# Gathering the two expert tables of a PEER layer as one table of 16 KB rows, into six buffers of two rows

## The chip, the cores and the metric

The kernel runs on the 8 NeuronCores of one Trainium2 chip, without exchange between them. Each core reads all weights that it needs and makes the result of 32 of the 256 tokens. The metric is the device time in microseconds of the slowest core, the median of several runs; lower is better.

## The reference

One encoder block for 256 tokens of width 2048, in float32: a conditioned RMSNorm, one wide projection, differential attention beside a gated scan (HGRN2), an output projection, and then the part that matters here, a mixture of small experts (PEER). Per token, 8 heads pick the best 16 of 16,384 experts each; an expert is a row `u[e]` and a row `v[e]` of 2048 float32 (8 KB each).

```python
e = (jnp.take_along_axis(i1, ci // PEER_TOPK, axis=-1) * PEER_N_KEYS
     + jnp.take_along_axis(i2, ci % PEER_TOPK, axis=-1))
g = jax.nn.softmax(sc, axis=-1)
...
us = jnp.take(u, et, axis=0)
a = jax.nn.gelu(jnp.einsum('td,tkd->tk', xt, us), approximate=False) * gt
vs = jnp.take(v, et, axis=0)
return jnp.einsum('tk,tkd->td', a, vs)
...
x = x + gate2[:, None, :] * _peer(h2, ...)
return _rmsnorm(x, final_norm_g)
```

## The kernel before

**Streaming.** For the first 750 us the kernel streams weights. SyncE loads 240 chunks of 1 MB (128 partitions of 8 KB) into `ring`, ten slots of 1 MB; a slot is loaded again when TensorE or VectorE has used it up. The last 16 chunks are `w_query`, the projection that scores the experts, in four slabs WQ to WQ+3. The first two slabs give the scores of heads 0 to 3, the last two those of heads 4 to 7 (`expert_scores(b)`, b = 0 and 1).

**Partitions and pairs.** In the expert stage a partition stands for one of 32 tokens and one of 4 heads. With two halves of heads and 16 experts each there are `PAIRS` = 32 pairs of a u row and a v row per partition. `route(b)` on VectorE turns the scores of half b into 16 expert numbers `eidx[:, b, :]` (some 27 small instructions), and `gates(b)` makes their softmax weights. An indirect DMA on GpSimd then gathers, for one pair, 128 rows of u or of v, one for each partition: 1 MB.

**Buffers before.** The gathers go to `N_SLOTS` = 13 buffers of one row: three of their own (`rows`, `EXTRA` = 3) and the ten ring slots, in the order in which the weights leave them. The list `order` sets the order of the gathers: four u, then four u and four v in turn by groups of `GROUP` = 4, the v of a group one group behind its u. Gather n waits (`freed`) for the operation that used the buffer 13 gathers ahead of it: for a u row that is the dot product on VectorE (`u_dotted`), for a v row the matmul on TensorE (`v_used`).

**The work on a pair.** VectorE takes the dot product of the u row with h2 (`tensor_tensor_reduce`, L1308, 128x2048) into `dots`. When the four dots of a group are there, ScalarE takes their gelu (L629), VectorE multiplies by the gates and spreads the result to `fa`, the left side of a matmul (`weights(g)`, L1290 and L1293), and TensorE adds fa times the v row to one PSUM bank (L950, four column blocks a pair). After four dots VectorE turns to `route(1)` and `gates(1)`; the remaining order is in the loop below. After the last pair a short tail adds the residual, normalizes and stores.

Of the kernel before, what the change touches and what calls it, by code (L numbers as in the profile page):

```python
# [32 lines left out]
P = 128  # L33
# [21 lines left out]
GROUP = 4  # L55
# [29 lines left out]
def layer(nc, a, out):  # L85
# [18 lines left out]
    with ctx:  # L104
# [73 lines left out]
        ef = place("ef", [P, TOPK])  # L178
        cg = place("cg", [P, TOPK])
# [140 lines left out]
        order = []  # L320
        for g in range(groups + 1):
            if g < groups:
                order += [("u", GROUP * g + n) for n in range(GROUP)]
            if g:
                order += [("v", GROUP * (g - 1) + n) for n in range(GROUP)]
        gather_at = {key: n for n, key in enumerate(order)}
        N_SLOTS = len(slots)

        last_chunk = {c % RING: c for c in range(len(chunks))}
        slot_of = list(range(EXTRA)) + [EXTRA + r for r in sorted(last_chunk, key=lambda r: last_chunk[r])]  # L330

        def gathered(eng, n):
            eng.wait_ge(S(f"rows_in{n % N_SLOTS}"), 16 * (n // N_SLOTS + 1))

        def freed(eng, n):

            table, pair = order[n]
            eng.wait_ge(S("u_dotted" if table == "u" else "v_used"), pair + 1)
# [19 lines left out]
        def _(pool):  # L358
# [40 lines left out]
            for n, (table, pair) in enumerate(order):  # L399
                if EXTRA <= n < N_SLOTS:  # L400

                    used_up(pool, last_chunk[slot_of[n] - EXTRA])
                if n >= N_SLOTS:
                    freed(pool, n - N_SLOTS)
                b, k = divmod(pair, TOPK)
                if k == 0 and table == "u":
                    pool.wait_ge(S("eidx_ready"), b + 1)
                pool.indirect_dma_start(out=slots[slot_of[n % N_SLOTS]], out_offset=None, in_=a[table],  # L408
                                        in_offset=bass.IndirectOffsetOnAxis(ap=eidx[:, b, k:k + 1], axis=0))\
                    .then_inc(S(f"rows_in{n % N_SLOTS}"), 16)  # L410

# [225 lines left out]
        def _(pe):  # L637
# [306 lines left out]
            for pair in range(PAIRS):  # L944
                n = gather_at["v", pair]
                if pair % GROUP == 0:
                    pe.wait_ge(S("fa_ready"), pair // GROUP + 1)
                gathered(pe, n)
                for g in range(NG):
                    mm = pe.matmul(ps[2][OWN * g:OWN * g + OWN, :], fa[:, (pair // GROUP) % 2, pair % GROUP, :],  # L950
                                   slots[slot_of[n % N_SLOTS]][:, W * g:W * g + W], start=(pair == 0), stop=(pair == PAIRS - 1),
# [451 lines left out]
```

## Time and profile before

| | |
|---|---|
| median of 3 runs | 970.64 us (969.21 to 972.45) |
| the profiled execution | 967.7 us, of which the span on its slowest core (core 2) is 965.8 us |
| spans of the 8 cores | 961.2 to 965.8 us |
| busy on the page's core: TensorE, VectorE, ScalarE, GpSimd | 64%, 38%, 10%, 8% |
| bytes moved per core | 322.70 MB |
| mean DMA rate over the span | 334 GB/s |

The span runs from the first to the last instruction of a core; 1.9 us of the execution's time lie outside it. The DMA share is the mean busy share of a core's 16 DMA engines, and it stands near its full value over nearly the whole span, whereas no compute engine does. Releasers in the views of time are what ended an engine's idle time.

### The profile page before, as it was taken

Reading aid. Unit: us, or ns where it says so; the run is one execution under the profiler, and the core shown is the slowest. Engines: PE = TensorE matmul, PEld = TensorE weight load, DVE = VectorE, ACT = ScalarE, POOL = GpSimd, SP = SyncE. Lnnn points to the kernel's source line nnn. Section 1 sums busy time; section 2 is a strip of 40 time slices with the busy share of each in tenths; the row PEclk is TensorE's granted clock in tenths of the full one; section 3 lists DMA queues with packets and bytes.
Section 4 is the critical chain, followed back from the end, with each engine's and each line's share of the span. In section 5 each row is a group of like instructions: output and inputs, shape, how many; then the busy total and the mean of one; then the engine's idle time right before and its main releaser. Section 6 shows DMA issues by size and latency. Waiting matters only on the chain.

```text
span 965.0 us, 6168 instructions; the slowest of 8 cores (961.2 to 965.8 us)
## 1 busy us (share of the span) xinstructions
PE 614.3 (64%) x2482; PEld 252.5 (26%) x2482; DVE 369.3 (38%) x396; ACT 100.5 (10%) x178; POOL 81.8 (8%) x85
## 2 busy tenths in 40 slices
PE   2220297778887888789878979877667823323325
PEld 1120232223432343234323335332123300000000
DVE  2769664344344334333433111000021473343341
ACT  1100020001110001000102232110021110000000
POOL 2000000000000000000000000000000673233300
PEclk9655588999899899998989978586556655555555
DMA  9999999999999999999999999999999899999995
GB/s 290 346 349 341 333 347 344 337 341 344 343 335 344 345 338 340 344 346 337 341 343 342 340 337 342 339 338 344 342 336 338 273 343 345 347 324 344 344 333 199
DMA packets 44390, 322.70 MB, mean 334 GB/s; under 512 B 4933, under 2 KB 5062, under 8 KB 5194
## 3 DMA queue, kind: packets, MB, share of 16 engines
q1 hardware_dynamic: 34856, 253.00, 76.8%
q0 software_dynamic: 9216, 67.11, 20.5%
q10 hardware_dynamic: 290, 2.20, 0.7%
q8 instruction: 19, 0.31, 0.2%
q14 instruction: 9, 0.07, 0.0%
HBM read 322.03 MB, written 0.26 MB: 334 GB/s over the span
## 4 chain that ended last, share of the span: by engine, by line
DMA 70%; PE 19%; DVE 6%; issue 2%; POOL 2%; SPq 1%; ACT 0%; POOLq 0%; DVEq 0%
PE ps L650 12%; DMA ring<-v_dram,eidx 10%; DMA ring<-w_v_dram 9%; DMA ring<-w_i_dram 8%; DMA ring<-u_dram,eidx 8%; DMA ring<-w_out_dram 7%; DMA ring<-w_ada_dram 6%; DMA ring<-w_maj_dram 6%; DMA ring<-w_gb_dram 5%; DVE acc L980 4%; DMA ring<-w_brb_dram 3%; DMA ring<-w_query_dram 3%; DMA ring<-w_min_dram 3%; PE ps L664 3%; DMA ring<-w_k_dram 3%; PE ps L688 2%
## 5 line engine op out<-in xcount | busy, mean ns | idle before, releaser
L650 PE MATMUL ps<-ring,hT 128*128 128x512 f32 x576 | 290.5, 662 | 74.6 <-DMA ring<-w_i_dram 18.0
L980 DVE SCALAR_TENSOR_TENSOR acc<-ring,cs,acc 128x2048 f32<-128x2048 f32 x90 | 212.3, 2359 | 218.9 <-DMA ring<-w_ada_dram 216.6
L650 PEld LDWEIGHTS ps<-ring,hT 128*128 128x128 f32 x576 | 118.2, 211 | 235.9 <-issue 146.6
L950 PE MATMUL ps<-ring,fa 128*32 128x512 f32 x224 | 54.2, 1060 | 107.3 <-DMA ring<-v_dram,eidx 92.9
L688 PE MATMUL ps<-ones,acc 128*128 128x1 f32 x160 | 25.2, 291 | 77.1 <-DVE acc L980 77.1
L1308 DVE CUSTOM_DVE_ANT_0 ring<-ring,h2rep 128x2048 f32<-128x2048 f32 x21 | 48.0, 2291 | 56.1 <-DMA ring<-u_dram,eidx 56.1
L664 PE MATMUL ps<-ring,hT 128*32 128x512 f32 x448 | 62.7, 644 | 10.2 <-DMA ring<-w_gb_dram 10.1
L950 PEld LDWEIGHTS ps<-ring,fa 128*32 128x32 f32 x224 | 5.9, 141 | 155.6 <-issue 95.4
L688 PEld LDWEIGHTS ps<-ones,acc 128*128 128x128 f32 x160 | 24.7, 248 | 80.1 <-DVE acc L980 77.5
L680 PEld LDWEIGHTS ps<-consts,ps_sb 128*128 128x128 f32 x224 | 37.7, 255 | 28.9 <-issue 28.8
L680 PE MATMUL ps<-consts,ps_sb 128*128 128x32 f32 x224 | 40.9, 336 | 2.7 <-ACT qpT L601 1.6
L393 POOL TENSOR_SCALAR oml<-lb 128x2048 f32<-128x2048 f32 x1 | 1.9, 1897 | 450.8 <-ACT lb L525 450.8
L408 POOL DMA_INDIRECT ring<-v_dram,eidx x28 | 35.5, 1267 | 45.7 <-DVE dots L1308 31.0
L664 PE MATMUL ps<-ring,yT 128*32 128x512 f32 x128 | 29.4, 1022 | 15.7 <-DMA ring<-w_out_dram 15.7
L1308 DVE CUSTOM_DVE_ANT_0 rows<-rows,h2rep 128x2048 f32<-128x2048 f32 x11 | 25.2, 2295 | 23.7 <-DMA rows<-u_dram,eidx 23.6
L450 ACT ACTIVATE ps_sb<-ps 128x512 f32<-128x512 f32 x28 | 16.8, 599 | 128.0 <-PE ps L664 128.0
L664 PE MATMUL ps<-ring,h2T 128*32 128x512 f32 x128 | 19.8, 739 | 10.1 <-DMA ring<-w_query_dram 7.8
L408 POOL DMA_INDIRECT ring<-u_dram,eidx x21 | 21.8, 1037 | 25.6 <-PE ps L950 19.2
L664 PEld LDWEIGHTS ps<-ring,hT 128*32 128x32 f32 x448 | 9.8, 112 | 52.9 <-issue 30.1
L408 POOL DMA_INDIRECT rows<-u_dram,eidx x11 | 10.5, 957 | 135.9 <-DVE eidx L1274 124.5
L1214 DVE TENSOR_TENSOR x1T<-ps,ada 128x128 f32<-128x128 f32 x4 | 1.2, 291 | 50.2 <-PE ps L680 50.2
L950 PE MATMUL ps<-rows,fa 128*32 128x512 f32 x32 | 7.7, 1058 | 16.8 <-DMA rows<-v_dram,eidx 16.8
(249 smaller groups left out, 342.9 us busy)
## 6 DMA issues: line engine op xcount, KB each, us to landing
ring<-w_ada_dram SPq DMA_DIRECT2D x96, 1024.0 KB, 27.1
ring<-w_ga_dram SPq DMA_DIRECT2D x16, 1024.0 KB, 23.8
ring<-w_gb_dram SPq DMA_DIRECT2D x16, 1024.0 KB, 27.7
ring<-w_out_dram SPq DMA_DIRECT2D x16, 1024.0 KB, 31.3
ring<-w_query_dram SPq DMA_DIRECT2D x16, 1024.0 KB, 28.7
ring<-w_k_dram SPq DMA_DIRECT2D x8, 1024.0 KB, 25.6
ring<-w_q_dram SPq DMA_DIRECT2D x8, 1024.0 KB, 23.4
ring<-w_v_dram SPq DMA_DIRECT2D x8, 1024.0 KB, 27.5
```

What stands on the lines that cost most here:

```text
L393: pool.tensor_scalar(oml[:, :, :], lb[:, :, :], -1.0, 1.0, ALU.mult, ALU.add).then_inc(S("oml_ready"), 1)
L408: pool.indirect_dma_start(out=slots[slot_of[n % N_SLOTS]], out_offset=None, in_=a[table], in_offset=bass.IndirectOffsetOnAxis(ap=eidx[:, b ...
L450: act.activation(dst, ps[2 + i % 2][:, :], ACT.Copy).then_inc(S("own_read"), 1)
L650: mm = pe.matmul(ps[t][:, :], hT[:, 4 * j + k, P * t:P * t + P], ring[:, c % RING, k, :], start=(j == 0 and k == 0), stop=(j == 3 and k == 3))
L664: mm = pe.matmul(ps[2 + i % 2][OWN * k:OWN * k + OWN, :], lhs[:, 4 * j + k, 0:OWN], ring[:, c % RING, k, :], start=(j == 0), stop=(j == la ...
L680: mm = pe.matmul(folded[:, OWN * n:OWN * n + OWN], src[:, P * n:P * n + P], fold, start=True, stop=True)
L688: mm = pe.matmul(ps[7][:, KT * s + k:KT * s + k + 1], acc[:, s % 2, P * k:P * k + P], ones[:, 0:1], start=True, stop=True)
L950: mm = pe.matmul(ps[2][OWN * g:OWN * g + OWN, :], fa[:, (pair // GROUP) % 2, pair % GROUP, :], slots[slot_of[n % N_SLOTS]][:, W * g:W * g ...
L980: ins = dve.scalar_tensor_tensor(d, w, cs[:, k:k + 1], d, ALU.mult, ALU.add)
L1214: dve.tensor_tensor(x1T[:, at, :], folded3, ada[:, GATE1, at].unsqueeze(2).broadcast_to([P, 4, OWN]), ALU.mult)\
L1308: dve.tensor_tensor_reduce(rows, rows, h2rep[:, :], 1.0, 0.0, ALU.mult, ALU.add, dots[:, pair_n:pair_n + 1])\
```

## The change

The host lays the tables side by side, `uv[e] = (u[e], v[e])`, 16 KB a row. One gather of 2 MB now brings both rows of a pair. The thirteen buffers of one row become six of two rows: one of its own (`EXTRA` = 1), and the ring as five double slots, each of which needs both of its chunks used up. A buffer comes free only when TensorE has used the v row (`v_used`). `GROUP` falls from 4 to 2, so gelu and `weights` run sixteen times instead of eight, and `weights(g)` follows the dots of its own group at once. The last two pairs (`LATE` = 2) are still gathered as single rows, both u rows first and then both v rows, from the same table seen as 8 KB rows at numbers 2e and 2e+1 (`elate`).

```diff
-GROUP = 4
+GROUP = 2
+LATE = 2
...
-        while top[0] + 4 * D <= after_first:
-            slots.append(place(f"rows{len(slots)}", [P, D])[:, :])
+        while top[0] + 4 * 2 * D <= after_first:
+            slots.append(place(f"rows{len(slots)}", [P, 2 * D])[:, :])
         EXTRA = len(slots)
-        slots += [ring[:, n, :, :].rearrange("p a b -> p (a b)") for n in range(RING)]
+        slots += [ring[:, 2 * n:2 * n + 2, :, :].rearrange("p c a b -> p (c a b)") for n in range(RING // 2)]
...
+            def buffer_free(pair):
+                if EXTRA <= pair < N_SLOTS:
+                    last = last_chunk[slot_of[pair] - EXTRA]
+                    used_up(pool, last - 1)
+                    used_up(pool, last)
+                if pair >= N_SLOTS:
+                    pool.wait_ge(S("v_used"), pair - N_SLOTS + 1)
+
+            for pair in range(WHOLE):
+                buffer_free(pair)
...
+            pool.wait_ge(S("late_ready"), 2)
+            single = a["uv"].rearrange("e (t d) -> (e t) d", t=2)
+            for half in range(2):
+                for m in range(LATE):
+                    if half == 0:
+                        buffer_free(WHOLE + m)
+                    pool.indirect_dma_start(out=rows_of(WHOLE + m, half), out_offset=None, in_=single,
+                                            in_offset=bass.IndirectOffsetOnAxis(ap=elate[:, half, m:m + 1], axis=0))\
+                        .then_inc(S(f"late_in{half}{m}"), 16)
...
             for pair_n in range(PAIRS):
                 if pair_n == GROUP:
                     route(1)
+                    step("late_f", dve.tensor_scalar(elf[:, 0, :], ef[:, TOPK - LATE:TOPK], 2.0, None, ALU.mult))
+                    step("late_f", dve.tensor_scalar(elf[:, 1, :], elf[:, 0, :], 1.0, None, ALU.add))
+                    for half in range(2):
+                        dve.tensor_copy(elate[:, half, :], elf[:, half, :]).then_inc(S("late_ready"), 1)
                     gates(1)
-                n = gather_at["u", pair_n]
-                gathered(dve, n)
+                    weights(0)
+                gathered(dve, pair_n, 0)
...
-                if k == 1 and g:
-                    weights(g - 1)
-            weights(groups - 1)
+                if pair_n % GROUP == GROUP - 1 and pair_n >= GROUP:
+                    weights(pair_n // GROUP)
```

GpSimd's queue from the first gather on, in the kernel before (a number behind x counts equal rows):

```order
L408 DMA rows_118<-u_dram,eidx 128x2048
L408 DMA rows_119<-u_dram,eidx 128x2048
L408 DMA rows_120<-u_dram,eidx 128x2048
L408 DMA ring<-u_dram,eidx 128x2048 x5
L408 DMA ring<-v_dram,eidx 128x2048 x4
```

And in the changed kernel, the last whole pairs and the four late gathers:

```order
L413 DMA rows_120<-uv_dram,eidx 128x4096
L413 DMA ring<-uv_dram,eidx 128x4096 x5
L422 DMA rows_120<-uv_dram,elate 128x2048
L422 DMA ring<-uv_dram,elate 128x2048
L422 DMA rows_120<-uv_dram,elate 128x2048
L422 DMA ring<-uv_dram,elate 128x2048
```

The two rows with 128x4096 stand five times in the queue, one behind the other, and of these only the last time is shown; 64 gathers of 1 MB have become 30 of 2 MB and 4 of 1 MB.

VectorE's queue around the end of `route(1)` in the kernel before: the rows from the last routing step to the first `weights`.

```order
L1274 CAST eidx<-ef 128x16
L1279 RECIPROCAL rt<-rt 128x1
L1280 TENSOR_SCALAR gate<-cg,rt 128x16
L1308 ISA ring,dots<-ring,h2rep 128x2048
L1308 ISA dots 128x1
L1308 ISA ring,dots<-ring,h2rep 128x2048
L1308 ISA dots 128x1
L1290 TENSOR_TENSOR av<-gel,gate 128x4
L1293 TENSOR_TENSOR fa<-consts,av 128x128
```

The same place in the changed kernel:

```order
L1287 CAST eidx<-ef 128x16
L1312 TENSOR_SCALAR elf<-ef 128x2
L1313 TENSOR_SCALAR elf<-elf 128x2
L1315 CAST elate<-elf 128x2 x2
L1292 RECIPROCAL rt<-rt 128x1
L1293 TENSOR_SCALAR gate<-cg,rt 128x16
L1303 TENSOR_TENSOR av<-gel,gate 128x2
L1306 TENSOR_TENSOR fa<-consts,av 128x64
L1324 ISA ring,dots<-ring,h2rep 128x2048
L1324 ISA dots 128x1
```

Four small instructions have come in, and the first `weights` stands ahead of the next dot instead of behind two of them. Ahead of `route(1)` stand two dots instead of four.

## Rows read from the trace of the kernel before

**Rows 1.** The DMA view of core 2: share and rate in 40 slices.

```profile
core 2 of [0, 1, 2, 3, 4, 5, 6, 7], span 965.8 us
DMA  8999999999999999999999999999999899999996
GB/s 281 339 344 342 340 335 337 341 345 345 335 345 344 340 340 339 347 338 330 343 339 343 341 343 336 340 342 340 345 334 341 285 341 345 346 322 344 346 330 208
```

**Rows 2.** DMA queues (packets, MB, share of 16 engines) and one issue.

```profile
q1 hardware_dynamic: 34856, 253.00, 76.8%
q0 software_dynamic: 9216, 67.11, 20.5%
q10 hardware_dynamic: 290, 2.20, 0.7%
...
hT<-xT_dram ACTq DMA_DIRECT2D x1, 2048.0 KB, 17.3
```

**Rows 3.** Busy time by stage, then clock, DMA share, GB/s.

```profile
804.00:920.00 116.00, 36.77 (x152) 3.98 (x152) 45.34 (x49) 1.03 (x5) 35.04 (x38) 0.50 0.99 340
...
946.00:954.00 8.00, 5.71 (x24) 0.54 (x24) 0.00 (x0) 0.00 (x0) 0.00 (x0) 0.50 1.00 349
954.00:958.00 4.00, 2.19 (x12) 0.41 (x16) 0.00 (x0) 0.00 (x0) 0.00 (x0) 0.50 0.39 147
```

**Rows 4.** The same view where streaming gives way to gathering.

```profile
748.00:752.00 4.00, 4.00 (x55) 2.50 (x55) 3.79 (x12) 0.62 (x2) 0.00 (x0) 1.00 0.86 295
752.00:756.00 4.00, 3.12 (x25) 0.56 (x17) 0.55 (x3) 2.28 (x4) 2.27 (x3) 1.00 0.50 193
756.00:760.00 4.00, 1.06 (x8) 0.16 (x8) 0.04 (x1) 0.00 (x0) 3.08 (x4) 1.00 1.00 317
760.00:764.00 4.00, 3.33 (x16) 1.94 (x16) 1.79 (x1) 0.76 (x2) 3.08 (x4) 0.62 0.96 260
```

**Rows 5.** GpSimd by time: start, us, what [idle before <-releaser].

```profile
753.12 1.17 POOL L408 DMA_INDIRECT rows<-u_dram,eidx  x1 [122.62 <-DVE eidx L1274]
...
762.05 0.94 POOL L408 DMA_INDIRECT ring<-u_dram,eidx  x1 [0.31 <-PE ps L664]
...
779.42 0.94 POOL L408 DMA_INDIRECT ring<-v_dram,eidx  x1 [0.30 <-issue]
785.47 2.75 POOL L408 DMA_INDIRECT ring<-v_dram,eidx  x1 [5.12 <-DVE dots L1308]
...
919.64 0.94 POOL L408 DMA_INDIRECT ring<-v_dram,eidx  x1 [2.49 <-PE ps L950]
```

**Rows 6.** VectorE by time, 770 to 793 us.

```profile
772.28 2.29 DVE L1308 CUSTOM_DVE_ANT_0 ring<-ring,h2rep 128x2048 f32<-128x2048 f32 x1 [0.84 <-DMA ring<-u_dram,eidx]
...
774.50 0.48 DVE L1232 MAX8 vals<-sc 128x8 f32<-128x128 f32 x2
...
782.63 0.23 DVE L1280 TENSOR_SCALAR gate<-cg,rt 128x16 f32<-128x16 f32 x1
...
787.33 0.16 DVE L1290 TENSOR_TENSOR av<-gel,gate 128x4 f32<-128x4 f32 x1
787.53 0.29 DVE L1293 TENSOR_TENSOR fa<-consts,av 128x128 f32<-128x128 f32 x1
```

**Rows 7.** TensorE and ScalarE by time, 756 to 782 us.

```profile
760.47 1.49 PE L664 MATMUL ps<-ring,h2T 128*32 128x512 f32 x8 [2.89 <-DMA ring<-w_query_dram]
...
768.18 0.38 ACT L603 ACTIVATE sc<-ps 128x256 f32<-128x256 f32 x1 [1.71 <-PE ps L903]
...
781.62 0.20 ACT L629 ACTIVATE gel<-dots 128x4 f32<-128x4 f32 x1
```

**Rows 8.** The end by time, all engines.

```profile
955.26 1.93 PE L950 MATMUL ps<-ring,fa 128*32 128x512 f32 x8 [1.54 <-DMA ring<-v_dram,eidx]
...
957.74 1.64 PE L950 MATMUL ps<-ring,fa 128*32 128x512 f32 x8 [0.55 <-DMA ring<-v_dram,eidx]
...
963.36 0.35 SPq L354 DMA_DIRECT2D out_dram<-sqf  x1
```

More of the change, by code:

```diff
@@ L178, in layer @@
         ef = place("ef", [P, TOPK])
+        elf = place("elf", [P, 2, LATE])
+        elate = place("elate", [P, 2, LATE], U32)
         cg = place("cg", [P, TOPK])
@@ L319, in layer, with rows_of, gathered @@
         groups = PAIRS // GROUP
[L320 to L326, printed above, removed]
         N_SLOTS = len(slots)
-        last_chunk = {c % RING: c for c in range(len(chunks))}
+        WHOLE = PAIRS - LATE
+        last_chunk = {c % RING // 2: c for c in range(len(chunks))}
         slot_of = list(range(EXTRA)) + [EXTRA + r for r in sorted(last_chunk, key=lambda r: last_chunk[r])]
[L332 to L338, printed above, removed]
+        def rows_of(pair, half):
+            return slots[slot_of[pair % N_SLOTS]][:, D * half:D * half + D]
+        def gathered(eng, pair, half):
+            if pair < WHOLE:
+                eng.wait_ge(S(f"rows_in{pair % N_SLOTS}"), 16 * (pair // N_SLOTS + 1))
+            else:
+                eng.wait_ge(S(f"late_in{half}{pair - WHOLE}"), 16)
         block = ctx.enter_context(nc.Block())
@@ L396, in _ @@
             where(sel[:, :], sel[:, :], [[-1, P]], OWN - 1, OWN, ALU.is_ge)
[L399 to L404, printed above, removed]
+            def buffer_free(pair):
[7 more added lines that the diff above has]
+                buffer_free(pair)
                 b, k = divmod(pair, TOPK)
-                if k == 0 and table == "u":
+                if k == 0:
                     pool.wait_ge(S("eidx_ready"), b + 1)
-                pool.indirect_dma_start(out=slots[slot_of[n % N_SLOTS]], out_offset=None, in_=a[table],
+                pool.indirect_dma_start(out=slots[slot_of[pair % N_SLOTS]], out_offset=None, in_=a["uv"],
                                         in_offset=bass.IndirectOffsetOnAxis(ap=eidx[:, b, k:k + 1], axis=0))\
-                    .then_inc(S(f"rows_in{n % N_SLOTS}"), 16)
+                    .then_inc(S(f"rows_in{pair % N_SLOTS}"), 16)
+            pool.wait_ge(S("late_ready"), 2)
[7 more added lines that the diff above has]
+                        .then_inc(S(f"late_in{half}{m}"), 16)
         @block.scalar
@@ L944, in _ @@
             for pair in range(PAIRS):
-                n = gather_at["v", pair]
                 if pair % GROUP == 0:
                     pe.wait_ge(S("fa_ready"), pair // GROUP + 1)
-                gathered(pe, n)
+                gathered(pe, pair, 1)
                 for g in range(NG):
                     mm = pe.matmul(ps[2][OWN * g:OWN * g + OWN, :], fa[:, (pair // GROUP) % 2, pair % GROUP, :],
-                                   slots[slot_of[n % N_SLOTS]][:, W * g:W * g + W], start=(pair == 0), stop=(pair == PAIRS - 1),
+                                   rows_of(pair, 1)[:, W * g:W * g + W], start=(pair == 0), stop=(pair == PAIRS - 1),
                                    tile_position=(0, OWN * g))
@@ L1364 @@
         "quarter": np.stack([b_ada[5].reshape(NG, W), x["final_norm_g"].reshape(NG, W)], 1),
-        "u": x["peer_u"][0],
-        "v": x["peer_v"][0],
+        "uv": np.concatenate([x["peer_u"][0], x["peer_v"][0]], 1),
         **w,
```

3 lines of the change are left out of this document (1 added, 2 removed).

## The prediction

> **What bounds the kernel now.** The DMA view comes first [rows 1]: the 16 DMA engines are busy in nearly every slice, at about 340 GB/s from the second slice to the last but one. The queue rows say by what [rows 2]: 76.8% of the span goes to the streamed weights (253.00 MB), 20.5% to the gathers (67.11 MB). The stage rows confirm it inside the gather stage [rows 3]: between 804 and 920 us the DMA share is 0.99 at 340 GB/s, while VectorE is busy 45.34 and TensorE 36.77 of 116 us. So the path is: bytes through the DMA engines, and a tail behind the last byte. The last gather is issued at 919.64 us [rows 5], the last matmul on a gathered row starts at 957.74 when its row lands, and the store is issued at 963.36 [rows 8]; the span is 965.8 [rows 1]. There is one hole, seen where streaming gives way to gathering [rows 4]: from 748 to 756 us the share falls to 0.86 and 0.50. The expert numbers come late, the first gather is issued at 753.12 [rows 5], and some DMA engines are done with the weights while others still bring the last chunk, which TensorE gets at 760.47 [rows 7].
>
> **The change part by part.**
>
> *Bytes.* Unchanged: 30 x 2.097 + 4 x 1.049 = 67.11 MB. At the measured pace of the gather queue, 20.5% of 965.8 = 198.0 us for 67.11 MB, or 339 GB/s [rows 1, 2], they cost what they cost now.
>
> *Wider rows.* 62.9 MB of it move as rows of 16 KB instead of 8. Does a byte get cheaper or dearer? No gather before had that width, so I bound it. The streamed chunks, in perfect order, run at 253.00 / (76.8% of 965.8 = 741.7 us) = 341 GB/s, the scattered rows of 8 KB at 339 [rows 1, 2]: order in memory is worth under 1%, which speaks against a gain from longer contiguous pieces. The one load whose partitions are 16 KB each is `hT` (2 MB over 128 partitions), and it is nearly all of queue q10 [rows 2]: 2.20 MB in 0.7% of the span, 6.76 us, 325 GB/s; the rounding of the 0.7 makes that 304 to 350. For 62.9 MB that is 193.5 us at 325, 179.7 at 350 and 206.9 at 304, against 185.5 at 339: +8.0, -5.8 and +21.4 us. I take 0, since the rows at 341 and 339 rest on 320 MB and the q10 row on 2 MB, beside other loads. If the gather were cut into pieces of 8 KB after all, the term is 0 as well.
>
> *Fewer gathers.* GpSimd issues 34 instead of 64, of about 0.94 us each [rows 5]: 28 us less on an engine that nobody waits for while the DMA engines have work. Worth 0. The cover is the work in flight: 17 gathers are issued by 779.42 [rows 5], and a gather of 2 MB lasts 6.2 us at 340 GB/s.
>
> The Trainium skill, in DMA: Bandwidth & Descriptors, section Bandwidth (Measured) and its fit of a fixed 2.0 us plus the bytes at 436 GB/s, would have larger transfers pay, 30 x 2.0 = 60 us less as an estimate if each transfer stood alone. The share of 0.99 [rows 3] says that they overlap, so I do not add it.
>
> *The hand-over.* The first gather is issued when `eidx` is there, 753.12, as now. The first buffer is free; the next four need chunks that are used up by then or nearly so, and the sixth needs the last chunk of `w_query`, used at 760.47 + 1.49 = 761.96 [rows 7]; the kernel before has its eighth gather issued at 762.05 without a stop [rows 5]. Six pairs are 12 MB in flight by about 763, against 8 or 9 before. The hole at 748 to 756 is over before any of this counts: 0.
>
> *The second routing.* Before, four dots stand ahead of it, the last at 772.28 when the fourth megabyte has landed; now two dots, but of two pairs, and the second u row lands with the fourth megabyte too. So `route(1)` starts at 774.50 as before [rows 6]. It and the gates end at 782.63 + 0.23 = 782.86. Four new small instructions of 0.16 to 0.23 us with their waits add about 0.8. The first gelu is at 781.62 already [rows 7], so `weights(0)` (0.16 + 0.29 and gaps, 0.5) ends at 784.2. TensorE then takes 1.93 us a pair [rows 8], pair 0 is released at 786.2, and the gather of pair 6 is issued at about 786.4, that of pair 7 at 788.4. Before, the gather after the pause was issued at 785.47 [rows 5].
>
> *What is in flight then.* This is the term that could turn. At 3.08 us a megabyte from 772.28 on [rows 6], 8.6 MB have landed by 786.4, so 3.4 of the 12 MB are outstanding: 10.5 us of work. Before, 17 were issued at that moment, so 8 to 9 MB or 26 us. From issue to flow it takes some 2 to 3 us (753.12 to the window at full share from 756 [rows 4, 5]). On the mean 7 us are spare. But the engines do not run even: at the hand-over the share fell from 748 on although the last chunk came at 760.47, a spread of some 10 us [rows 4, 7]. A few engines may stand idle for a few microseconds. The hole at the hand-over cost (0.14 + 0.50) x 4 = 2.6 us [rows 4]; this one is at most about as deep, and at least nothing. I take 0.4.
>
> *Steady state.* Pairs land every 6.2 us. The first of a group waits for the second one's row (6.2), its dot (2.29), gelu (0.20), weights (0.5) and its matmuls (1.93): released 11.1 us after it landed, the second 13.1 - 6.2 = 6.9 us after [rows 6 to 8]. Six buffers are a round of 37 us, so at the worst moment 37 - 6.2 - 11.1 = 19.7 us of transfers are still out. That is over the spread of 10. Cost 0. VectorE gets 8 more `weights` and 4 small instructions, 5 us in a stage where it idles more than half: 0.
>
> *The tail.* The last four gathers are u30, u31, v30, v31, so u31 lands 6.2 us ahead of v31 (the last two rows before came 2.5 us apart, 955.26 to 957.74, hence at least 5.5). Dot, gelu and weights are 3.0, after which v30 runs 1.93: 4.9 of the 5.5. The last matmuls start when v31 lands, as now, and the rest is unchanged. Cost 0, or up to 1 if landings bunch.
>
> Sum: 0 + 0 + 0.4 + 0 + 0 = +0.4 us on the span of 965.8 and on the execution of 967.7. The median before is 970.64, 2.9 above that execution, so I forecast 971.0.
>
> **The rivals.**
>
> *A. Large transfers move faster.* Every gather carries a fixed part that fewer gathers would save, or the wide row runs at the upper bound of q10. Price: -5.8 us, 965. For it: the share is 0.99, not 1.00, and the hand-over windows at 760 to 764 run at only 260 GB/s with share 0.96 while many small gathers start [rows 4]. Against: 339 and 341 GB/s for scattered and ordered rows look like one common limit that packets don't set [rows 2].
>
> *B. The shallow window runs dry.* Place: pair 6 at 786 us, behind route, `weights(0)` and the first v matmuls. It decides from the point where pair 6 flows later than the leading engines finish pair 5. Price: one hole like that at the hand-over, 2.6 us, plus some of it again at pairs 8 to 12 until the lead has evened out, 3.5 in all: 974. For it: the spread of 10 us against 10.5 outstanding. Against: before the end the share is 1.00 until 954 and falls to 0.39 only from 954 to 958 [rows 3], so within gathering the spread is 3 to 4 us. One way into it leads past the last `w_query` chunk: on the engines that are late, gather packets of 16 KB take turns with weight packets of 8, and the chunk could come some 3 us later than 760.47. The scores of the second half are there at 768.18 + 0.38 and used at 774.50 [rows 6, 7], so that has 5.9 us of slack and I give it nothing.
>
> The Trainium skill (DMA: Bandwidth & Descriptors, Queues, rings and completion order) says that an engine takes turns between queue rows packet by packet, which is the mechanism of that last way.
>
> *C. The wide row is dearer.* Place: all 30 whole gathers. q10's own pace holds, 325 instead of 339 GB/s: +8.0 us, 979. It makes the kernel slower beyond what can be measured once a wide byte costs 1.6% more. For it: the only row that shows such a width [rows 2]. Against: it is 2 MB at the start, beside other loads, in a figure of one digit.
>
> **How the numbers follow.** Within 0.3% (2.9 us) is about what a measurement of this kernel can tell from no change. My forecast, a change between -1 and +2 us: 0.50 (969.5 to 972.7 by itself). A: 0.20. B: 0.17, of which 0.15 lies above the bound. C: 0.13. So faster 0.20, same 0.52, slower 0.28. The range takes in A and B and the lower part of C: 965 to 976.5, which leaves out most of C and a little of A.
>
> **What would show it.** Right: gather queue near 198 us of engine time less under 1%; share 0.99 from 790 to 950; `route(1)` near 774.5, the seventh gather near 786.4, GpSimd then issuing two gathers every 12.3 us; last landing within 1 us of now; the same 8 us from the last landing to the end of the span. Wrong by A or C: the same share at another GB/s in the gather stage. Wrong by B: a window between 786 and 800 us with a share under 0.9. It would also be wrong if a gather of 16 KB rows used fewer engines, or if a slip of the route past 7 us left every engine idle, where each further microsecond counts in full.

## The result, and the profile after

The changed kernel takes 967.11 us (966.17 to 968.21), the kernel before 969.82 (969.21 to 972.45), eight runs each: a ratio of 0.9966, with a 95% interval of 0.9956 to 0.9976. By that ratio it is 0.34% or 3.3 us less (the two medians are 2.7 us apart): small, but beyond the 0.3% called no change. The forecast was 971.0 against a median of 970.64, so no change; 967.11 lies inside the range of 965 to 976.5. The spans of the eight cores are 960.1 to 964.1 us, 962.1 in the mean; before they were 964.5 in the mean. The page shows core 1, the slowest.

First the DMA view of the changed kernel, and its queues (packets, MB, share of 16 engines), which answer to [rows 1, 2].

```profile
core 1 of [0, 1, 2, 3, 4, 5, 6, 7], span 964.1 us
DMA  8999999999999999999999999999999999999995
GB/s 278 343 346 340 328 344 345 333 346 343 340 335 340 349 331 338 345 343 332 346 340 343 341 339 343 342 336 342 340 339 342 291 344 343 349 341 348 341 345 195
...
q1 hardware_dynamic: 34856, 253.00, 77.1%
q0 software_dynamic: 4896, 67.11, 20.3%
```

The gather queue has 4896 packets instead of 9216 for the same bytes, and 20.3% of 964.1 = 195.7 us instead of 198.0. That is 1.2% less, though the rounding of the two shares makes it 0.7 to 1.6%. In the slices one spot differs clearly: before, there is a 322 four slices behind the 285 of the hand-over [rows 1]; now 341 to 349 stand behind the 291 up to the end. The 330 ahead of the last slice before is less of a sign by itself, since the streamed part has slices of 328 to 333 in both kernels.

The windows cut that spot out. Here is core 2 of both kernels, 768 to 944 us. A line has the stretch and its length, then the busy time (and the number of instructions) of TensorE's matmuls, its weight loads, VectorE, ScalarE and GpSimd, then the clock, the DMA share and the GB/s. Before,

```profile
768.00:844.00 76.00, 24.20 (x96) 3.27 (x99) 41.28 (x73) 3.85 (x10) 35.29 (x29) 0.52 0.99 344
844.00:856.00 12.00, 3.24 (x16) 0.20 (x8) 5.66 (x7) 0.00 (x0) 3.19 (x4) 0.50 0.99 298
856.00:932.00 76.00, 23.23 (x96) 2.52 (x96) 30.99 (x32) 0.62 (x3) 20.24 (x22) 0.50 0.99 345
932.00:944.00 12.00, 5.05 (x24) 0.64 (x24) 2.75 (x4) 1.69 (x3) 0.00 (x0) 0.50 0.99 305
```

and after:

```profile
768.00:844.00 76.00, 26.13 (x112) 4.86 (x108) 40.35 (x78) 4.26 (x12) 20.46 (x12) 0.54 0.99 344
844.00:856.00 12.00, 3.64 (x16) 0.59 (x16) 4.50 (x7) 0.20 (x1) 3.07 (x2) 0.59 0.99 340
856.00:932.00 76.00, 23.24 (x108) 4.15 (x112) 31.63 (x41) 1.43 (x7) 20.55 (x14) 0.54 0.99 347
932.00:944.00 12.00, 3.15 (x20) 0.40 (x12) 6.46 (x7) 0.20 (x1) 0.00 (x0) 0.64 0.98 320
```

Before, the gathers have two dips of 12 us in which the engines count as busy (0.99) but move 298 and 305 GB/s. In the changed kernel the first is gone and the second is shallow. This table has the GB/s of such windows as means over the eight cores:

| kernel | 760 to 844 | 844 to 856 | 856 to 932 | 932 to 944 |
|---|---|---|---|---|
| before | 339.0 | 303.6 | 344.5 | 305.5 |
| changed | 340.6 | 342.2 | 346.0 | 329.0 |
| `e1_narrow_in_new_buffers` | 339.5 | 301.8 | 343.5 | 310.4 |
| changed, on another chip | 338.4 | 344.2 | 343.0 | 335.9 |

In time: the first dip 12 x (342.2 - 303.6) / 342.2 = 1.4 us; the second 12 x (329.0 - 305.5) / 340 = 0.8, roughly, since the gathering ends in this stretch; the long stretches 84 x 1.6 / 341 + 76 x 1.5 / 346 = 0.4 + 0.3. Together 2.9 us, against 2.4 in the mean span and 3.3 by the ratio. So in this pair of traces most of the gain is the two spots, and the long stretches are 0.7 us of 160. That second part is the less certain: from 856 to 932 us `e3_shift_after` (2 MB gathers) and `e1_narrow_in_new_buffers` (1 MB gathers), traced on one chip, run at 346.9 and 343.5 GB/s, 1.0% apart instead of 0.4%, and the changed kernel on another chip runs at 343.0.

GpSimd on core 1 of the changed kernel by time (start, us, what, idle before and its releaser), which answers to [rows 5]:

```profile
752.48 1.17 POOL L413 DMA_INDIRECT rows<-uv_dram,eidx  x1 [129.87 <-PE ps L678]
...
757.54 0.94 POOL L413 DMA_INDIRECT ring<-uv_dram,eidx  x1 [0.27 <-issue]
768.45 1.44 POOL L413 DMA_INDIRECT ring<-uv_dram,eidx  x1 [9.98 <-PE ps L678]
787.02 2.89 POOL L413 DMA_INDIRECT rows<-uv_dram,eidx  x1 [17.13 <-PE ps L963]
790.18 0.94 POOL L413 DMA_INDIRECT ring<-uv_dram,eidx  x1 [0.27 <-issue]
...
827.65 0.94 POOL L413 DMA_INDIRECT ring<-uv_dram,eidx  x1 [8.61 <-PE ps L963]
829.35 2.72 POOL L413 DMA_INDIRECT ring<-uv_dram,eidx  x1 [0.77 <-PE ps L963]
839.79 0.94 POOL L413 DMA_INDIRECT ring<-uv_dram,eidx  x1 [7.71 <-PE ps L963]
```

The seventh gather is issued at 787.02; in the steady stretch two gathers go out every 12.1 us (827.65 to 839.79). The sixth came at 768.45, behind the last `w_query` chunk. The rows of TensorE, ScalarE and VectorE around it, and the windows behind the seventh, all on core 1, answer to [rows 6, 7]:

```profile
765.71 1.94 PE L678 MATMUL ps<-ring,h2T 128*32 128x512 f32 x8 [7.09 <-DMA ring<-w_query_dram]
```

```profile
773.47 0.38 ACT L617 ACTIVATE sc<-ps 128x256 f32<-128x256 f32 x1 [1.32 <-PE ps L917]
```

```profile
775.32 0.48 DVE L1245 MAX8 vals<-sc 128x8 f32<-128x128 f32 x2
```

```profile
784.00:788.00 4.00, 3.21 (x16) 0.69 (x16) 3.93 (x6) 0.00 (x0) 0.98 (x1) 0.50 1.02 350
788.00:792.00 4.00, 2.58 (x16) 0.59 (x16) 2.00 (x5) 0.20 (x1) 2.85 (x2) 0.50 0.98 332
792.00:796.00 4.00, 1.50 (x8) 0.00 (x0) 1.80 (x2) 0.00 (x0) 3.44 (x2) 0.69 1.00 356
```

No hole follows the late seventh gather. And the end by time, which answers to [rows 8]: the last two pairs' matmuls and the store.

```profile
953.39 1.41 PE L963 MATMUL ps<-rows,fa 128*32 128x512 f32 x8 [2.95 <-DVE fa L1306]
...
955.58 1.94 PE L963 MATMUL ps<-ring,fa 128*32 128x512 f32 x8 [0.78 <-DMA ring<-uv_dram,elate]
...
961.68 0.35 SPq L354 DMA_DIRECT2D out_dram<-sqf  x1
```

The span ends 8.5 us behind the start of the last matmuls (964.1 - 955.58); before it was 8.1 (965.8 - 957.74).

### The profile page after: what moved, and what is told of

Same layout as the page of the kernel before. It is cut to its first block, busy times and chain, and to the rows that moved or that the text cites. A ratio compares the mean times of both kernels' runs of the same rounds, so it can differ in the third digit from the quotient of the medians.

```text
span 964.1 us, 6188 instructions; the slowest of 8 cores (960.1 to 964.1 us)
## 1 busy us (share of the span) xinstructions
PE 642.0 (67%) x2482; PEld 267.9 (28%) x2482; DVE 372.5 (39%) x416; ACT 102.2 (11%) x186; POOL 59.0 (6%) x55
## 3 DMA queue, kind: packets, MB, share of 16 engines
q0 software_dynamic: 4896, 67.11, 20.3%
## 4 chain that ended last, share of the span: by engine, by line
DMA 62%; PE 28%; DVE 7%; issue 1%; SPq 1%; POOL 1%; ACT 0%; POOLq 0%; DVEq 0%
PE ps L664 15%; DMA ring<-uv_dram,eidx 11%; DMA ring<-w_maj_dram 8%; DMA ring<-w_v_dram 8%; DMA ring<-w_query_dram 7%; DMA ring<-w_ada_dram 6%; DVE acc L993 4%; PE ps L678 4%; DMA ring<-w_out_dram 3%; DMA ring<-w_brb_dram 3%; DMA ring<-w_gb_dram 3%; DMA ring<-w_k_dram 3%; DMA ring<-w_i_dram 3%; DMA ring<-uv_dram,elate 3%; DMA ring<-w_bra_dram 3%; PE ps L702 2%
## 5 line engine op out<-in xcount | busy, mean ns | idle before, releaser
L664 PE MATMUL ps<-ring,hT 128*128 128x512 f32 x576 | 311.6, 702 | 50.6 <-DMA ring<-w_k_dram 15.2
L664 PEld LDWEIGHTS ps<-ring,hT 128*128 128x128 f32 x576 | 124.8, 223 | 224.3 <-issue 158.7
L963 PE MATMUL ps<-ring,fa 128*32 128x512 f32 x208 | 47.3, 1046 | 77.8 <-DVE fa L1306 77.0
L1324 DVE CUSTOM_DVE_ANT_0 ring<-ring,h2rep 128x2048 f32<-128x2048 f32 x26 | 59.5, 2292 | 77.5 <-DMA ring<-uv_dram,eidx 76.5
L678 PE MATMUL ps<-ring,hT 128*32 128x512 f32 x448 | 67.1, 697 | 1.8 <-DMA ring<-w_gb_dram 1.8
L413 POOL DMA_INDIRECT ring<-uv_dram,eidx x25 | 39.1, 1565 | 75.5 <-PE ps L963 63.9
L963 PE MATMUL ps<-rows,fa 128*32 128x512 f32 x48 | 11.1, 1012 | 43.6 <-DVE fa L1306 37.8
L678 PE MATMUL ps<-ring,h2T 128*32 128x512 f32 x128 | 21.2, 776 | 15.8 <-DMA ring<-w_query_dram 13.5
L1324 DVE CUSTOM_DVE_ANT_0 rows<-rows,h2rep 128x2048 f32<-128x2048 f32 x6 | 13.8, 2292 | 24.3 <-DMA rows<-uv_dram,eidx 23.9
L643 ACT ACTIVATE gel<-dots 128x2 f32<-128x2 f32 x16 | 3.3, 204 | 167.2 <-DVE dots L1324 167.2
L413 POOL DMA_INDIRECT rows<-uv_dram,eidx x5 | 6.9, 1373 | 172.5 <-PE ps L678 129.9
```

The costliest lines, as they stand in the source:

```text
L413: pool.indirect_dma_start(out=slots[slot_of[pair % N_SLOTS]], out_offset=None, in_=a["uv"], in_offset=bass.IndirectOffsetOnAxis(ap=eidx[:, ...
L643: act.activation(gel[:, GROUP * g:GROUP * g + GROUP], dots[:, GROUP * g:GROUP * g + GROUP], ACT.Gelu)\
L664: mm = pe.matmul(ps[t][:, :], hT[:, 4 * j + k, P * t:P * t + P], ring[:, c % RING, k, :], start=(j == 0 and k == 0), stop=(j == 3 and k == 3))
L678: mm = pe.matmul(ps[2 + i % 2][OWN * k:OWN * k + OWN, :], lhs[:, 4 * j + k, 0:OWN], ring[:, c % RING, k, :], start=(j == 0), stop=(j == la ...
L1324: dve.tensor_tensor_reduce(rows, rows, h2rep[:, :], 1.0, 0.0, ALU.mult, ALU.add, dots[:, pair_n:pair_n + 1])\
```

## The experiments

The theory W: the width of a gathered row, or the number of gathers, which the change ties to it, is worth the gain. The first rival: the gain comes from the new buffers, the groups or the order (called B in the expectation of `e1_narrow_in_new_buffers`). The second, Q: the dips sit at fixed places of GpSimd's DMA queue, counted from its first entry, and the change only moved what stands there. The expectations of `e2_shift_before`, `e3_shift_after` and `e6_spacers_before` call Q "theory W in its sharper form"; that the dips keep their time is P there and R in the last two tests. C in the expectation of `e11_half_partitions` is the number of the gathers. These letters are not those of the prediction's rivals A, B and C.

Ratios are to the kernel before, timed beside each kernel; the brackets are 95% intervals. The runs were made on several chips, and the kernel before took 967.39 to 972.52 us on them, so ratios can be compared between experiments and microseconds cannot.

**Back to narrow gathers.** `e1_narrow_in_new_buffers` keeps all of the change but gathers the two halves of a pair apart, as rows of 8 KB. That undoes the width and the number of the gathers together. Two small VectorE instructions in each routing make the row numbers 2e and 2e+1 (cut here, like the doubled count in the waits):

```diff
-                pool.indirect_dma_start(out=slots[slot_of[pair % N_SLOTS]], out_offset=None, in_=a["uv"],
-                                        in_offset=bass.IndirectOffsetOnAxis(ap=eidx[:, b, k:k + 1], axis=0))\
...
+                for half in range(2):
+                    pool.indirect_dma_start(out=rows_of(pair, half), out_offset=None, in_=a["uv"].rearrange("e (t d) -> (e t) d", t=2),
+                                            in_offset=bass.IndirectOffsetOnAxis(ap=edx[:, b, half, k:k + 1], axis=0))\
```

> The changed kernel with one thing undone: each pair is brought by two gathers of 8 KB rows instead of one of 16 KB rows, into the same six double buffers, with the same groups, the same waits (both halves awaited together) and the same late pairs. Two small VectorE steps per routing make the doubled numbers. Theory W (the gain of 3 us lies in the number of row packets: the kernel before shows three stretches of the gather stage, at 760, 848 and 938 us, where the rate falls to 260 to 300 GB/s on all cores, 28 to 29 gathers apart, and the changed kernel, with half the gathers, has two that are flatter; it also runs at 346 instead of 344 GB/s between them): this kernel is back at the time before, 969.5 to 970.5, with three dips and 344 GB/s between. Theory B (the gain is due to the buffers, the group of two, the interleaved order of u and v): this kernel keeps the time of the changed one, 967.

Measured: 968.96 us, 1.0008 [0.9999, 1.0017], and both dips are back, on all eight cores (table above); here core 2:

```profile
844.00:856.00 12.00, 3.64 (x16) 0.59 (x16) 4.99 (x6) 0.20 (x1) 5.03 (x4) 0.50 0.99 307
856.00:932.00 76.00, 21.85 (x96) 3.56 (x96) 30.90 (x38) 1.22 (x6) 31.26 (x24) 0.54 0.99 343
932.00:944.00 12.00, 3.64 (x16) 0.59 (x16) 4.70 (x6) 0.20 (x1) 0.00 (x0) 0.50 1.00 313
```

The first rival falls: buffers, groups, order and tail are worth nothing that this interval shows. What gains is the gather of 2 MB, by its width or by its number.

**The other direction.** `e4_half_rows` is the kernel before with each gather split into two of 4 KB rows, 128 gathers in all (the numbers in `edx` are made as above):

```diff
+                for half in range(2):
+                    pool.indirect_dma_start(out=slots[slot_of[n % N_SLOTS]][:, D // 2 * half:D // 2 * half + D // 2], out_offset=None,
+                                            in_=a[table].rearrange("e (t d) -> (e t) d", t=2),
+                                            in_offset=bass.IndirectOffsetOnAxis(ap=edx[:, b, half, k:k + 1], axis=0))\
```

> The kernel before with every gather split into two of 4 KB rows (128 gathers of 0.5 MB, same buffers, same order). Theory W: the dips come every 14 MB, 43 us apart, four or five of them, each with the same excess of some 1.3 us, so 2 to 3 us slower by the dips, and the rate between them falls by 1 to 2 GB/s or more, 0.5 to 1 us: 972.5 to 974. If the width of a row does not matter to the DMA engines and only the buffers did, the time stays at 969.8.

Measured: 980.04 us, 1.0114 [1.0100, 1.0129]. Core 0:

```profile
770.00:950.00 180.00, 51.25 (x210) 5.43 (x208) 80.89 (x116) 5.78 (x15) 147.06 (x109) 0.50 0.98 316
```

The rate falls to 316 GB/s at the same share, so narrower and more numerous gathers do cost more; but GpSimd is busy 147 of 180 us with issuing, so part of it may be that engine, and which part is not shown.

**The place in the queue.** `e2_shift_before` and `e3_shift_after` put five tiny gathers (128 times the same row of 64 bytes, results unused) ahead of the real ones, in the kernel before and in the changed one:

```diff
+            for m in range(5):
+                pool.indirect_dma_start(out=crumbs[:, 16 * m:16 * m + 16], out_offset=None, in_=grains,
+                                        in_offset=bass.IndirectOffsetOnAxis(ap=zidx[:, 0:1], axis=0)).then_inc(S("rows_in0"), 16)
```

> The kernel before with five tiny gathers (128 rows of 64 bytes each) ahead of the first real one. Theory W in its sharper form: the dips belong to fixed places in the gather queue that come round every 28 to 29 gathers, whatever the gathers move. Then the first dip falls on the tiny gathers and vanishes from 760, and the other two come five gathers (15 us) earlier, at about 833 and 921 us; two dips of 1.3 us in place of three, less some 0.4 us for the tiny gathers: 0.9 us faster, 968.9. Rival P (the dips belong to times or to data: the hand-over from the weights, the first rows of each half of heads): they stay at 760, 848 and 938 and the time stays at 969.8 or grows by the 0.4.

> The changed kernel with the same five tiny gathers ahead. By theory W the changed kernel pays two dips, 1.0 us at the start and 0.8 us at 940; with five places used up the first vanishes and the second comes five gathers of 6.15 us earlier, at about 905 to 915: 966.5, 0.5 faster than the changed kernel. By rival P no dip moves and the time is that of the changed kernel or 0.4 more.

Measured: 1.0084 [1.0071, 1.0097] and 1.0063 [1.0051, 1.0075]; both lose 8 to 9 us against their own kernel, where 0.4 was expected. Core 6 of `e2_shift_before` while they run:

```profile
632.00:652.00 20.00, 11.36 (x79) 5.24 (x82) 1.17 (x4) 1.79 (x3) 3.96 (x5) 0.73 0.98 201
```

20 us at 201 instead of 340 GB/s are 8.2 us, so the loss is in the tiny gathers themselves. So they told little of Q beyond the dip itself: in the first it is there (327 GB/s from 840 to 864 in the mean of the cores), in the second it is not (346.3 from 844 to 856).

`e6_spacers_before` uses 14 gathers of 512-byte rows, scattered and issued one after another far ahead of the hand-over, for the same test (the vector `far` of row numbers comes from the host):

```diff
+            for m in range(14):
+                pool.indirect_dma_start(out=crumbs[:, :], out_offset=None, in_=grains,
+                                        in_offset=bass.IndirectOffsetOnAxis(ap=far[:, m:m + 1], axis=0)).then_inc(S("rows_in0"), 16)
+                pool.wait_ge(S("rows_in0"), 16 * (m + 1))
```

> The kernel before with fourteen spacer gathers (128 distinct rows of 512 bytes each, one at a time from about 630 us on, so 128 descriptors each like a real gather) ahead of the first real one. Theory W, sharper form: a dip stands at a fixed place of the gather queue that comes round every 28 to 29 gathers. The stretches of low rate then move half a round: to the gathers near number 15 and 43, about 801 and 888 us, and the ones at 760, 848 and 938 us are gone or small. In time: one dip of 1.3 us fewer, and the spacers' 0.9 MB cost 2.7 us or a little more, so 1 to 2 us slower than before. Rival P: the dips stay at 760, 848 and 938 us, and the time is 2.7 us or more above before.

Measured: 973.82 us, 1.0038 [1.0023, 1.0053]; core 7:

```profile
800.00:812.00 12.00, 3.87 (x16) 0.41 (x16) 4.46 (x3) 0.00 (x0) 5.60 (x6) 0.50 0.99 342
...
844.00:864.00 20.00, 7.14 (x32) 0.60 (x24) 6.58 (x8) 0.00 (x0) 5.62 (x6) 0.50 0.98 318
...
884.00:896.00 12.00, 1.93 (x8) 0.23 (x8) 7.27 (x8) 0.20 (x1) 3.54 (x4) 0.50 1.01 343
```

By Q in this form the dips should stand at 801 and 888 us, and there is none; there is one from 844 to 864, where it was. Since spacers of 512 bytes need not fill a queue as whole gathers do, the last two runs used whole 1 MB gathers, 14 and 20 of them (same edit, with `out=slots[0], in_=a["u"]`).

> The kernel before with fourteen whole extra gathers (128 rows of 8 KB, just like the real ones, one at a time from about 630 us on) ahead of the first real one; they cost some 43 us of streaming, so only the places of the dips are looked at. Theory Q (a dip comes at fixed places of the gather queue, once in about 28.5 gathers of 128 rows): within the 64 real gathers the dips stand at about number 15 to 17 and 43 to 46, 45 and 133 us behind the first real gather. Rival R (they follow the restart behind the hand-over, then echo every 29 gathers): they stay at number 30 to 32 and 59 to 61, 90 and 178 us behind it.

> The same with twenty. Theory Q: dips at about number 9 to 12 and 37 to 40, 27 and 113 us behind the first real gather. Rival R: at number 30 to 32 and 59 to 61 again.

Measured, one execution each: 1014.71 and 1050.12 us, which hold the spacers' bytes and a later start; only the places of the dips are read. Core 5 of `e12_full_spacers_14`, whose first real gather is issued at 801.85:

```profile
844.00:860.00 16.00, 2.04 (x12) 0.20 (x8) 9.56 (x10) 0.20 (x1) 4.95 (x6) 0.50 0.98 332
860.00:896.00 36.00, 15.33 (x64) 1.68 (x64) 9.56 (x10) 0.20 (x1) 11.24 (x12) 0.50 0.99 345
896.00:912.00 16.00, 2.09 (x12) 0.23 (x8) 10.23 (x11) 0.21 (x1) 8.33 (x5) 0.50 0.99 324
```

And core 1 of `e13_full_spacers_20`, first real gather at 836.37:

```profile
868.00:884.00 16.00, 7.74 (x32) 0.83 (x32) 7.96 (x9) 0.20 (x1) 11.56 (x8) 0.50 0.99 347
884.00:924.00 40.00, 11.60 (x48) 1.26 (x48) 17.77 (x20) 0.41 (x2) 12.19 (x13) 0.50 0.99 346
924.00:940.00 16.00, 3.88 (x17) 0.40 (x16) 7.32 (x8) 0.00 (x0) 4.69 (x5) 0.50 0.98 322
```

The dip moved with the start of gathering and not with the place in the queue: its middle is 850 - 753 = 97 us behind the first real gather before, 904 - 802 = 102 and 932 - 836 = 96 here. Q falls, in its form of one count from the first entry: its place in `e12_full_spacers_14` is 844 to 860, which runs at 332 on this core but at 343 in the mean of the eight, and its place in `e13_full_spacers_20` is 863 to 872, where 860 to 876 runs at 347 and 345 in that mean.

In all six traces of gathers of 128 rows of 8 KB (before, e1, e2, e6, e12, e13) a dip follows the start after some 30 gathers; in none of the eight with 2 MB gathers is there one at 844 to 856. A rival is left that these runs cannot exclude: a dip some 30 gathers behind the start of gathering, whatever their size. With gathers of 2 MB it would fall at about 940 us, where the gathering ends. From 932 to 944 the changed kernel runs at 329.0, on another chip at 335.9, and `e10_no_late` (below) and `e3_shift_after` at 343.0 and 346.6, so the last two speak against it and don't settle it. What makes the dip is open.

**Buffers.** `e5_5_buffers` is the changed kernel with `N_SLOTS = 5`, to see the hole of the prediction's rival B.

> The changed kernel with five double buffers in place of six. Prediction's steady state: a round of 31 us, 14 us of transfers outstanding at the worst moment in the steady part, but at the second routing only 8.6 of 10 MB are still to come, 4.5 us, of which 2 to 3 pass until a new gather flows. Rival B's mechanism (the window runs dry behind the routing) should then show: a window near 786 us with a share under 0.9 and 1 to 3 us more than the changed kernel (ratio to before 0.998 to 1.000). If the window is no limit even so, the time stays at that of the changed kernel, ratio 0.9966.

Measured: 970.50 us, 0.9998 [0.9988, 1.0008]. Core 5:

```profile
780.00:788.00 8.00, 1.90 (x12) 0.67 (x16) 7.58 (x25) 2.86 (x6) 0.00 (x0) 0.50 0.97 353
788.00:792.00 4.00, 2.58 (x15) 0.20 (x8) 2.80 (x6) 0.20 (x1) 3.41 (x2) 0.50 0.33 139
792.00:796.00 4.00, 2.78 (x16) 0.39 (x8) 2.30 (x2) 0.00 (x0) 2.76 (x3) 0.67 0.75 258
```

The hole of rival B is at its place, behind the route and the first v matmuls: (0.67 + 0.25) x 4 = 3.7 us, close to the 3.5 that B had, and the whole gain is gone. With one buffer more it isn't there.

**Width in the streaming.** `e7_wide_stream` is the changed kernel with weight chunks paired by the host, 120 loads of 2 MB with 16 KB a partition; `e8_narrow_stream` has the same 120 loads with each partition's 16 KB in two pieces of 8:

```diff
-                sp.dma_start(ring[:, c % RING, :, :], src).then_inc(S(f"landed{c % RING}"), 16)
+                if c % 2:
+                    r = c % RING - 1
+                    sp.dma_start(ring[:, r:r + 2, :, :], a["flow"][c // 2]).then_inc(S(f"landed{r}"), 16)
```

```diff
+                    sp.dma_start(ring[:, r:r + 2, :, :], a["flow"][c // 2].rearrange("c p a b -> p c a b")).then_inc(S(f"landed{r}"), 16)
```

> The changed kernel, and the streamed weights too laid out in the order of use as double chunks whose partitions are 16 KB rows (120 DMAs of 2 MB in place of 240 of 1 MB; ring slots are given back in pairs). Theory W: a byte in a 16 KB row is 0.6% cheaper (346 against 344 GB/s in the gather stage); over the 742 us of streaming that is up to 4.4 us, so 962 to 964, ratio to before 0.992 to 0.994, if the coarser slots cost nothing. Rival: the gain belongs to the gather queue alone, the streamed part stays at 341 GB/s, and the time is that of the changed kernel (ratio 0.9966) or 1 to 3 us more by the first chunk, which comes 3 us later.

> The same as the wide stream, with 8 KB rows in each 2 MB DMA (each partition gets two rows from two places). It tells the width of a row from the number and size of the DMAs. Theory W: no gain by width, so the time of the changed kernel, 967, ratio 0.9966, or 1 to 3 us more for the coarser slots. If the wide stream is faster than this one, the difference is what the width is worth in streaming.

Measured: 965.25 us, 0.9956 [0.9939, 0.9972], and 968.78 us, 0.9986 [0.9978, 0.9995]. Core 2 of the wide one, and its queue:

```profile
100.00:740.00 640.00, 502.00 (x2009) 216.88 (x2010) 208.92 (x196) 79.47 (x140) 2.47 (x3) 0.84 1.00 343
...
q1 hardware_dynamic: 17576, 252.99, 77.3%
```

And of the narrow one:

```profile
100.00:740.00 640.00, 498.26 (x1958) 216.07 (x1962) 208.87 (x190) 77.85 (x135) 2.47 (x3) 0.84 1.00 339
...
q1 hardware_dynamic: 32936, 252.99, 77.1%
```

With the number and size of loads equal, width alone is 342.6 against 338.9 GB/s in the mean of the cores: 1.1%, or 7 us over 640. The mean span differs by 6.6 us (958.4 and 965.0), the slowest core's by 4.3 and the timed runs by 3.5: the wide stream leaves the cores further apart (952.5 to 962.5), and the slowest is the metric. Over all timed runs of the two the mean spans are 959.6 and 964.9 us.

Against the stream as it was, 240 loads of 1 MB in rows of 8 KB, the gain is smaller: `e5_5_buffers`, on the same chip, streams at 339.8 in this window, so the wide stream is 0.8% faster than that. Half as many loads of the same row width, 338.9, are no faster at all. In the stream it is the width that gains, and the number of loads does not.

**Another chip.** The changed kernel and the wide stream again, on another chip, timed side by side:

> The changed kernel itself once more, on the chip of the next three, so that they stand against it and not only against the kernel before. Ratio to before 0.9966, within 0.9956 to 0.9976, and again less time between the first and the last gathered byte (some 199 against 202 us) with the same 8 to 9 us behind it.

> The wide stream again beside the changed kernel. Theory W (a byte in a 16 KB row is cheaper, in streaming too): faster than the changed kernel by 1 to 4 us, ratio to before 0.992 to 0.996. Rival: the earlier 0.9956 was the gather stage's gain alone and the two agree.

Measured: 971.06 us, 0.9982 [0.9972, 0.9991], and 969.41 us, 0.9963 [0.9950, 0.9975]. The change itself is worth 0.18% or 1.7 us here instead of 0.34%. Its rate from 844 to 856 us is 344.2 GB/s, so it has no dip there on this chip either; the kernel before was not traced on it, so how its 1.7 us divide is not shown. The wide stream is the fastest version of all, by 1.6 us over the changed kernel here, though the two intervals just overlap. Their mean spans over all timed runs are 962.7 and 966.4 us, and the stream from 100 to 740 us runs at 340.9 against 339.5 GB/s, 0.4% faster instead of 0.8.

**Half the partitions.** `e11_half_partitions` splits each gather into two of 64 partitions with rows of 16 KB, to part width from number. The upper half takes its expert numbers from another choice of the lower half, so it computes another function.

```diff
+                for q, kk_ in ((slice(0, P // 2), k), (slice(P // 2, P), (k + 5) % TOPK)):
+                    pool.indirect_dma_start(out=slots[slot_of[pair % N_SLOTS]][q, :], out_offset=None, in_=a["uv"],
+                                            in_offset=bass.IndirectOffsetOnAxis(ap=eidx[0:P // 2, b, kk_:kk_ + 1], axis=0))\
```

> The changed kernel with each 16 KB-row gather cut in two by partitions: 60 gathers of 64 rows of 16 KB, 1 MB each, plus the four late ones. The number and size of the gathers is that of the kernel before, the width of the rows that of the changed one. The upper half of the partitions takes the expert numbers of the lower half, of another choice, so what it computes there is not the reference. Theory W (the width of a row is what pays): time of the changed kernel, ratio 0.9966 (0.995 to 0.998), and no dip near 848. Rival C (fewer, larger gathers are what pays): back at before, ratio 0.999 to 1.001, with dips 28 to 29 gathers apart at 848 and 938.

Measured: 1081.37 us, 1.1126 [1.1110, 1.1143]; core 1:

```profile
800.00:1000.00 200.00, 36.37 (x164) 5.94 (x160) 50.53 (x61) 2.04 (x10) 38.65 (x44) 0.54 1.01 214
```

Neither theory had this price: a gather into 64 partitions moves 214 GB/s at a full share. At that rate a dip to 300 could not show, so the run can't part width from number. The Trainium skill (SBUF — State Buffer, Door 1: The DMA port swizzle) says that partitions 0 to 63 reach 8 of the 16 ports and 64 to 127 the other 8, and puts the rate of all 16 at 436 GB/s; half of that is an estimate of 218. The 214 of this trace agrees with it.

**The late rows.** `e10_no_late` is the changed kernel with `LATE = 0`: the last two pairs as whole ones too.

> The changed kernel with the last two pairs gathered as whole 16 KB rows too (32 gathers of 2 MB). Every theory: the stage moves the same bytes, and behind the last landing stand a dot (2.3), gelu and weights (0.8) and two pairs on TensorE (3.9) in place of one (1.7 to 1.9): 5 us more than the changed kernel, ratio to before 1.001 to 1.003. If it costs much less, the late single rows were not needed.

Measured: 974.80 us, 1.0024 [1.0014, 1.0034], so 4.1 us (0.0042 x 972.5) above the changed kernel timed beside it. Core 2 at its end:

```profile
960.09 2.29 DVE L1317 CUSTOM_DVE_ANT_0 ring<-ring,h2rep 128x2048 f32<-128x2048 f32 x1 [4.82 <-DMA ring<-uv_dram,eidx]
...
963.14 1.93 PE L960 MATMUL ps<-rows,fa 128*32 128x512 f32 x8 [9.88 <-DVE fa L1303]
...
964.84 1.93 PE L960 MATMUL ps<-ring,fa 128*32 128x512 f32 x8
```

Behind the last landing now stand a dot, a gelu, `weights` and two pairs' matmuls instead of one's. Without the late rows the change would have been a loss of 0.24% on this chip.

## Why the prediction was wrong

**Bytes.** Right: the same 67.11 MB.

**Wider rows and fewer gathers, the step that failed.** Both terms were put at 0, and together they are about -3 us: 3.3 by the ratio, 2.4 in the mean span. Undone together, in `e1_narrow_in_new_buffers`, they bring back the time before. How they share it in the gathers is open. The issuing that fewer gathers save is hidden, as was said (GpSimd is busy 35 of 116 us in [rows 3]), but that says nothing of what the DMA engines do with fewer, larger gathers. For the width speaks the stream: there half the loads at the same width gave nothing, and the width gave 1.1%. The 60 us that the prediction took from the Trainium skill (DMA: Bandwidth & Descriptors, Anatomy of one DMA — SWDGE (gpsimd) path, the fit with a fixed 2.0 us a transfer) as an estimate for transfers that stand alone were not there to be had; leaving them out was right.

"I take 0" for the width had a range beside it (-5.8 to +21.4), from the one load `hT`, whose lower side held the -3; rival A carried it with 0.20, so the whole range held the result although its middle did not. The reason for 0 was that ordered and scattered rows run at 341 and 339 GB/s, so that packets set no limit. Both of those rates are of 8 KB rows and say nothing of 16. Rival A's evidence was looked for in a fixed cost, spread evenly; what was there is mostly a loss at two spots. The 339 is a mean that takes in long stretches at 339.0 and 344.5 and two dips at 304 and 306, and the first dip stood in the slices that the prediction quoted: the 322 behind the hand-over in [rows 1]. The stage row of [rows 3], 340 over 804 to 920, averaged it away.

**Rival C** is refuted: a wide row is not dearer; in the streaming, with equal loads, it is 1.1% cheaper.

**The hand-over.** No cost shows, as said, though not by the course that was said. The sixth gather was to go out at about 763; on core 2 it did (763.26), on core 1 it went at 768.45, because the last `w_query` chunk was used at 765.71. Over the eight cores that chunk is used at 762.8 in the mean (759.53 to 765.71) instead of 759.1 (756.82 to 760.47), 3.7 us later where rival B had "some 3". On core 1 the scores were ready at 773.47 + 0.38 and used at 775.32: of the 5.9 us of slack 1.5 were left, and on core 4 they came at 773.01, 0.1 us ahead of their use at 773.10. The cover just held, and that was luck: the prediction's 5.9 us were core 2's of before, and the delay was priced at nothing.

The traces also show what delays the chunk. This table has the time from the first gather's issue to the use of the last `w_query` chunk, in the mean of the eight cores:

| kernel | weight rows | gather rows | us |
|---|---|---|---|
| before | 8 KB | 8 KB | 7.3 |
| `e1_narrow_in_new_buffers` | 8 KB | 8 KB | 6.8 |
| `e7_wide_stream`, `e7_again` | 16 KB | 16 KB | 6.5, 7.3 |
| changed, `changed_again` | 8 KB | 16 KB | 10.7, 9.2 |
| `e8_narrow_stream` | 8 KB | 16 KB | 11.0 |

Single cores scatter (5.8 to 8.3 before, 7.3 to 13.5 in the changed kernel, 4.2 to 14.8 in `e7_again`), so only the means are read. Between `e7_wide_stream` and `e8_narrow_stream` only the width of the weight rows differs. In the mean the weights come late where the gathers' rows are wider than theirs, and not where both are equal. The Trainium skill (DMA: Bandwidth & Descriptors, Queues, rings and completion order) has the engines take turns between queues by packet; these times agree with it, since by such turns the queue with larger packets moves more bytes in the same time.

**The second routing.** Right to about 1 us on core 1: `route(1)` at 775.32 (said 774.5) and the seventh gather at 787.02 (786.4). The eighth came at 790.18 (788.4), because the seventh's issue took 2.89 us.

**What is in flight.** The 0.4 us was 0: shares of 1.02, 0.98 and 1.00 from 784 to 796. The mechanism is real, as five buffers show, and with six the margin of 7 us was enough.

**Steady state and tail.** Right: two gathers every 12.1 us (said 12.3), the end within 0.5 us of before; the late rows are worth 4.1 us.

**Sum.** 0.4 was said. Without the failed term the other steps add to about 0, and that is what `e1_narrow_in_new_buffers` measured, 1.0008.

## What to carry to other kernels

Where a kernel is bound by bytes at a DMA share of 0.99, read the GB/s slice by slice before taking their mean as a limit: a slice 5% low at a full share is a loss that a coarser transfer may remove. Rows of 16 KB instead of 8 raised the rate of a stream by 1.1% at equal loads, and by 0.8 and 0.4% on two chips against the stream as it was. Gathers of 2 MB in such rows instead of 1 MB took 0.2 to 0.3% off a kernel, as long as the last transfers stay small (4.1 us here) and enough buffers cover the longer wait (the sixth was worth about 3 us). Where wide rows meet narrow ones, expect the narrow queue's last transfer later (2 to 4 us here). Price a width that no row shows by a kernel that changes nothing else.

## What the runs showed of the hardware

- Gathers of 1 MB (rows of 8 KB) have a dip, to 302 to 327 GB/s in windows of 12 to 24 us at full share, some 97 us behind their start, and another later; gathers of 2 MB (rows of 16 KB) don't show the first. Its cause is open, and so is whether width or number of gathers removes it.
- In a stream of 2 MB loads, 16 KB a row instead of 8 is 342.6 against 338.9 GB/s; at 8 KB a row, 120 loads of 2 MB are no faster than 240 of 1 MB (338.9 and 339.8).
- Beside gathers in 16 KB rows the last chunk in 8 KB rows is used 9.2 to 11.0 us behind the first gather; with equal widths it is 6.5 to 7.3.
- Gathers into 64 partitions run at 214 GB/s at full share.
- Five gathers of 128 rows of 64 bytes, all of the same row and 40 KB in all, cost the stream beside them 8 us.
- The issue of an indirect DMA takes 0.94 us by itself, but 2.89 at 787.02 and 2.72 at 829.35, where VectorE is at work beside it (its dot products start at 786.82 and 828.97); here it was hidden.
